# Split fp32r products for the mix and pool stages, and full-height fp32r bias and mask products

## The diff under test

The stages mix and pool join `SPLIT_STAGES`: their 24 weight chunks are split by ScalarE and VectorE, their activations are kept as high and low parts (MIX_S, POOL_IN), and each plain product of 144 columns (128 in pool2 and pool3) becomes one of 288 (256) and one of 144 (128) columns, with a copy and a sum behind each slab. ple, swa, fox, proj and group stay plain. The bias product of the fox scores runs over all 128 rows, with BIAS cleared first by GpSimd, and the causal mask becomes an fp32r product with SLOPE[:, 0, :] (0.5 times the identity) and a mask of twice the size.

```diff
-SPLIT_STAGES = ("misc", "kb", "qb", "qa", "vb", "gate", "up", "down", "out")
+SPLIT_STAGES = ("misc", "kb", "qb", "qa", "vb", "gate", "mix", "up", "down", "pool", "out")
 MISC = CHUNKS["misc"]
...
         XTOK = at("XTOK", 128 * K, [P, 4, D])
+        MIX_S = at("MIX_S", 128 * K, [P, KT_D, 2, T], F32R)
         PLE_IN = at("PLE_IN", 128 * K, [P, KT_D, T])
...
         ACT_A = at("ACT_A", o, [P, KT_D, 2, T], F32R)
-        POOL_IN = at("POOL_IN", o, [P, KT_D, T])
-        Y, Y_LOW = at("Y", o + 4608, [P, KT_D, OWN]), at("Y_LOW", o + 4608, [P, KT_D, OWN], F32R)
+        POOL_IN = at("POOL_IN", o, [P, KT_D, 2, T], F32R)
+        Y, Y_LOW = at("Y", 96 * K, [P, KT_D, OWN]), at("Y_LOW", 96 * K, [P, KT_D, OWN], F32R)
         o += 9216
...
         CONST = at("CONST", o, [P, N_CONST])
-        IDENT, CAUSAL, TRIS, TRIN, ONES = (CONST[:, P * i:P * i + P] for i in range(5))
-        CAUSALH, FOLD = CONST[:, 5 * P:5 * P + T], CONST[:, 5 * P + T:N_CONST]
+        IDENT, TRIS, TRIN, ONES = (CONST[:, P * i:P * i + P] for i in range(4))
+        FOLD = CONST[:, 4 * P:N_CONST]
         o += 4 * N_CONST
-        N_CONSTR = 2 * BAND + TILES * P + HEADS + P
+        N_CONSTR = 2 * BAND + TILES * P + HEADS + P + P + T
         CONSTR, CONSTR_RAW = at("CONSTR", o, [P, N_CONSTR], F32R), at("CONSTR_RAW", o, [P, N_CONSTR])
...
         SEL = CONSTR[:, 2 * BAND + TILES * P:2 * BAND + TILES * P + HEADS]
-        SEL_HALO = CONSTR[:, 2 * BAND + TILES * P + HEADS:N_CONSTR]
+        SEL_HALO = CONSTR[:, 2 * BAND + TILES * P + HEADS:2 * BAND + TILES * P + HEADS + P]
+
+        CAUSAL, CAUSALH = CONSTR[:, N_CONSTR - P - T:N_CONSTR - T], CONSTR[:, N_CONSTR - T:N_CONSTR]
         o += 4 * N_CONSTR
...
         made = signal("made", [("hid", s) for s in range(8)] + [("pooled", 1)] + [("y", k) for k in range(KT_D)])
-        split_keys = [("mlp", k) for k in range(KT_D)] + [("hid", s) for s in range(8)]
+        split_keys = [("mix", 0), ("mix", 1)] + [("mlp", k) for k in range(KT_D)] + [("hid", s) for s in range(8)]
+        split_keys += [(n, k) for n in ("pool",) for k in range(KT_D)]
         a_high, a_low = signal("a_high", split_keys), signal("a_low", split_keys)
-        input_set = signal("input_set", [(n, k) for n in ("ple", "pool") for k in range(KT_D)])
+        input_set = signal("input_set", [("ple", k) for k in range(KT_D)])
         squares = [(n, i) for n in ("mlp", "ple") for i in range(2)] + [(n, i) for i in range(2) for n in ("final", "pool")]
...
             elif name.startswith("mix"):
-                moves[name] = MIX, lambda k: mixed.of(k // 4)
+                moves[name] = MIX_S, lambda k: a_low.of("mix", k // 4)
             elif name.startswith("up"):
...
             elif name.startswith("pool"):
-                moves[name] = POOL_IN, lambda k: input_set.of("pool", k)
+                moves[name] = POOL_IN, lambda k: a_low.of("pool", k)
             elif name.startswith("group"):
...
         second_banks = {n for i, n in enumerate(SLABS[SLABS.index("fox0"):]) if i % 2 == 0}
+
+        def span(name):
+            return OWN if name in own_only else T
...
-                            mv = tile[:, k, :, :].rearrange("p a t -> p (a t)")
-                            both, low_o = PS[:, b0 + b, 0:2 * T], PS[:, b0 + b, 0:T]
+                            n = span(name)
+                            mv = tile[:, k, :, T - n:T]
+                            both, low_o = PS[:, b0 + b, 0:2 * n].rearrange("p (a t) -> p a t", a=2), PS[:, b0 + b, 0:n]
                             high, low = part(HIGH, c, kk, P * b, P * b + P), part(LOW, c, kk, P * b, P * b + P)
...
                                 pe.matmul(both, high, mv, start=first, stop=False)
-                                ins = pe.matmul(low_o, low, mv[:, 0:T], start=False, stop=False)
+                                ins = pe.matmul(low_o, low, mv[:, 0, :], start=False, stop=False)
                             else:
-                                pe.matmul(low_o, low, mv[:, 0:T], start=False, stop=False)
+                                pe.matmul(low_o, low, mv[:, 0, :], start=False, stop=False)
                                 ins = pe.matmul(both, high, mv, start=False, stop=True)
...
                             w, kt = P * (b % 2) + 2 * P * (b // 2), 4 * s + 2 * (b // 2) + kk
-                        mv = tile[:, kt, HALO:T] if name in ("pool2", "pool3") else tile[:, kt, :]
+                        mv = tile[:, kt, :]
                         ins = pe.matmul(PS[:, b0 + b, 0:mv.shape[1]], part(RAW, c, kk, w, w + P), mv, start=first, stop=final)
...
                         pe.matmul(o, QS_LOW[:, n, :], KS[n % len(KS)][:, tok], start=False, stop=False)
-                        sel = SEL[0:40, n:n + 1].to_broadcast([40, P])
+                        sel = SEL[:, n:n + 1].to_broadcast([P, P])
                     else:
                         halo_scores("fox", o, lambda j: KT[:, j, tok])
-                        sel = SEL_HALO[0:40, :]
+                        sel = SEL_HALO
                     if half:
                         cols, mask = (slice(512 - OWN, 512), CAUSAL) if n < HEADS else (slice(512 - T, 512), CAUSALH)
-                        pe.matmul(PS[:, 5, cols], IDENT, mask, start=False, stop=False)
-                    ins = pe.matmul(o, sel, BIAS[0:40, tok], start=False, stop=True)
+                        pe.matmul(PS[:, 5, cols], SLOPE[:, 0, :], mask, start=False, stop=False)
+                    ins = pe.matmul(o, sel, BIAS[:, tok], start=False, stop=True)
                 ins.then_inc(*scored["fox"].up(n))
...
                 for k in range(4 * half, 4 * half + 4):
+                    if name.startswith(SPLIT_STAGES):
+                        high(tile[:, k, 0, :], H[:, k, :], ready(k), name, k, scale=gain[:, k:k + 1])
+                        continue
                     on.wait_ge(*ready(k))
...
                 b = banks_of(name)
-                copy(tmp(name)[:, :, :], PS[:, b:b + 4, T:2 * T]).then_inc(*slab_part.up(name))
+                n = span(name)
+                copy(tmp(name)[:, :, 0:n], PS[:, b:b + 4, n:2 * n]).then_inc(*slab_part.up(name))
...
             act.activation(FW[:, 3, :], FW[:, 2, :], ACT.Ln).then_inc(*log_act.up("ln"))
+            on.wait_ge(*bias_clear.of())
             on.wait_ge(*c_masked.of())
...
                         load_table(ACT.Sigmoid, 0)
-                if name.startswith(("up", "down")):
+                if name.startswith(("mix", "up", "down", "pool")):
                     low_part(name)
+                if name == "fox0":
+                    high(MIX_S[:, blocks(0), 0, :], MIX[:, blocks(0), :], mixed.of(0), "mix", 0)
+                elif name == "fox1":
+                    high(MIX_S[:, blocks(1), 0, :], MIX[:, blocks(1), :], mixed.of(1), "mix", 1)
                 if name.startswith("mix"):
...
+            def low_inputs(name, tile, half, gain):
+
+                for k in range(4 * half, 4 * half + 4):
+                    on.wait_ge(*a_high.of(name, k))
+                    dve.scalar_tensor_tensor(out=tile[:, k, 1, :], in0=H[:, k, :], scalar=gain[:, k:k + 1],
+                                             in1=tile[:, k, 0, :].bitcast(F32), op0=ALU.mult, op1=ALU.subtract).then_inc(*a_low.up(name, k))
+
             def add_up(name):
...
                 on.wait_ge(*slab_part.of(name))
-                b, v = banks_of(name), tmp(name)[:, :, :]
-                dve.tensor_tensor(v, PS[:, b:b + 4, 0:T], v, ALU.add).then_inc(*slab_sum.up(name))
+                n = span(name)
+                b, v = banks_of(name), tmp(name)[:, :, 0:n]
+                dve.tensor_tensor(v, PS[:, b:b + 4, 0:n], v, ALU.add).then_inc(*slab_sum.up(name))
                 on.wait_ge(*slab_sum.of(name))
...
             def u_scale(half):
-                u, b0 = U[:, blocks(half), :], banks_of(f"pool{half}")
+                u = U[:, blocks(half), :]
                 on.wait_ge(*pool_scale.of())
-                dve.tensor_tensor(u, PS[:, b0:b0 + 4, 0:T], per_token(SCALE[:, :]), ALU.mult).then_inc(*u_scaled.up(half))
+                dve.tensor_tensor(u, tmp(f"pool{half}")[:, :, :], per_token(SCALE[:, :]), ALU.mult).then_inc(*u_scaled.up(half))
                 on.wait_ge(*u_scaled.of(half))
...
                     dve.tensor_tensor(m, m, v, ALU.add).then_inc(*mixed.up(s))
+                    on.wait_ge(*mixed.of(s))
+                    low(MIX_S[:, blocks(s), :, :], m, "mix", s)
                 elif name.startswith("mix"):
                     on.wait_ge(*h_in.of())
-                    dve.tensor_tensor(h, h, sums, ALU.add).then_inc(*h_added.up("mix", s))
-                    for k in range(4 * s, 4 * s + 4):
-                        on.wait_ge(*a_high.of("mlp", k))
-                        dve.scalar_tensor_tensor(out=ACT_A[:, k, 1, :], in0=H[:, k, :], scalar=vec["g_mlp"][:, k:k + 1],
```

(30 more changed lines are left out.)

## What the kernel has to compute

```python
def first_block(x, p, g_mix, w_in, b_forget, swa_sinks, w_br_swa, w_br_fox, w_mix_out,
              g_mlp, w_ff1, w_ff2, g_ple, w_ple_gate, w_ple_proj, g_final):
    h = x                                        # (1, 1024, 1024) fp32, DEPTH = 1
    for i in range(DEPTH):
        u = rms_norm(h, g_mix[i])
        z = u @ w_in[i]
        q_a, k_a, v_a, q_b, k_b, v_b, f_b, gate_logits = jnp.split(z, SPLIT_POINTS, axis=-1)
        y_a = sliding_window_attention(q_a, k_a, v_a, swa_sinks[i]) @ w_br_swa[i]
        y_b = forgetting_attention(q_b, k_b, v_b, f_b + b_forget[i]) @ w_br_fox[i]
        gates = jax.nn.sigmoid(gate_logits).reshape(B, S, N_BRANCH, D_MODEL)
        mixed = gates[:, :, 0] * y_a + gates[:, :, 1] * y_b
        h = h + mixed @ w_mix_out[i]                               # stage mix
        u = rms_norm(h, g_mlp[i])
        h = h + jnp.square(jax.nn.relu(u @ w_ff1[i])) @ w_ff2[i]   # up, down
        ple_gate = jax.nn.sigmoid(rms_norm(h, g_ple[i]) @ w_ple_gate[i])   # ple
        h = h + ple_gate * (p[i] @ w_ple_proj[i])                  # proj
    return rms_norm(h, g_final)

def pool_mixer(h, in_w, group_w, group_b, scale, out_w):           # h: the normed rows
    u, gate = jnp.split(h @ in_w, 2, axis=-1)                      # pool0, pool1 | pool2, pool3
    ug = u.reshape(b, s, POOL_GROUPS, POOL_GROUP_DIM)
    pooled = jnp.stack([trailing_mean(ug[:, :, g], w) for g, w in enumerate((2, 4, 8, 16))], axis=2) - ug
    mixed = jnp.einsum('bsgc,gcd->bsgd', pooled, group_w) + group_b    # group0, group1
    y = mixed.reshape(b, s, POOL_WIDTH) * scale * jax.nn.silu(gate)
    return y @ out_w                                               # out0, out1

# forgetting_attention, for every block of 128 queries:
#   s = q k / 8 + c_q - c_k, with c the running sum of log_sigmoid(f);  -inf where k_pos > q_pos
#   out = softmax(s) v
# result: rms_norm_2(first + pool_mixer(rms_norm_2(first, norm_w_2), ...), final_norm_w_2)
```

## The kernel as it stood

| | |
|---|---|
| time, median of 3 runs | 479.99 us (478.95 to 480.42) |
| the profiled execution | 485.05 us, span of its slowest core 482.6 us, mean granted clock 0.944 |
| cores | 479.3 to 482.6 us, clocks 0.937 to 0.949 |
| busy on the slowest core | TensorE 470.0 us (97%), VectorE 276.8 (57%), ScalarE 231.5 (48%), GpSimd 52.7 (11%) |
| chain that ended last | TensorE 80%, DMA 7%, issue 6%, VectorE 3%, ScalarE 2% |
| mix products | 255.9 to 274.1 us |
| up products | 274.1 to 338.7 us |
| pool products | 420.9 to 460.2 us (group0 among them) |
| TensorE clock, 252 to 254, 254 to 256 us | 1.00, 0.82 |
| TensorE clock and records, 278 to 282, 286 to 290, 290 to 294 us | 0.81 and 30, 0.91 and 33, 1.00 and 35 |
| VectorE busy, 424 to 430, 430 to 436, 442 to 448 us | 2.57, 3.59, 5.86 of 6 us |
| fox bias product (40 x 512), other fp32r product (128 x 512) | 493 ns, 413 ns |

### One profiled run, no edit

One profiled execution on the slowest core, in us unless ns is written; L12 is line 12 of the kernel. 1 busy time (PEld: TensorE's weight loads), 2 busy tenths in 40 slices (PEclk: granted clock), 3 DMA queues, 4 the chain that ended last, 5 costly groups with the idle time before them and its releaser, 6 DMA issues.

```text
span 482.6 us, 7535 instructions; the slowest of 8 cores (479.3 to 482.6 us)
## 1 busy us (share of the span) xinstructions
PE 470.0 (97%) x3201; PEld 420.8 (87%) x3201; DVE 276.8 (57%) x394; ACT 231.5 (48%) x345; POOL 52.7 (11%) x50
## 2 busy tenths in 40 slices
PE   6999899999999999999999999999999999999995
PEld 3778788977777688888899999999999999999994
DVE  2740077845211495964321789988866753657672
ACT  4734612454332765644240676766654732551361
POOL 0023310000030111443100000000000000005200
PEclk8988899999999999999998899999999999888889
DMA  7969504840001734343758879979888888677761
GB/s 219 325 197 315 175 0 138 249 139 0 1 0 43 220 111 128 112 137 126 215 170 253 239 236 273 276 259 274 276 266 274 244 262 272 224 211 213 237 213 43
DMA packets 25536, 91.26 MB, mean 189 GB/s; under 512 B 3016, under 2 KB 3032, under 8 KB 25376
## 3 DMA queue, kind: packets, MB, share of 16 engines
q1 hardware_dynamic: 23472, 83.40, 55.5%
q0 software_dynamic: 1888, 7.35, 5.3%
q10 hardware_dynamic: 144, 0.04, 0.1%
HBM read 90.26 MB, written 0.52 MB: 188 GB/s over the span
## 4 chain that ended last, share of the span: by engine, by line
PE 80%; DMA 7%; issue 6%; DVE 3%; ACT 2%; POOL 1%; POOLq 0%; SPq 0%; DVEq 0%
PE PS L463 22%; PE PS L474 16%; PE PS L464 8%; PE PS L440 5%; PE PS L442 5%; PE PS L441 5%; DMA XTOK<-in_xtok 4%; DMA XRAW<-in_xt 3%; PE PS L467 2%; PE PS L705 2%; PE PS L717 2%; PE PS L697 2%; PE PS L639 1%; PE PS L688 1%; DVE WIN L1332 1%
## 5 line engine op out<-in xcount | busy, mean ns | idle before, releaser
L1025 DVE TENSOR_TENSOR LOW<-RAW,HIGH 128x1024 fp32r<-128x1024 f32 (+1 forms) x108 | 132.5, 1247 | 33.4 <-ACT HIGH L772 33.0
L772 ACT ACTIVATE HIGH<-RAW 128x1024 fp32r<-128x1024 f32 (+1 forms) x108 | 110.6, 1039 | 60.1 <-DMA RAW<-in_w 59.4
L463 PE MATMUL PS<-ACT_A,HIGH 128*128 128x288 f32 x392 | 99.3, 342 | 0.0
L464 PE MATMUL PS<-ACT_A,LOW 128*128 128x144 f32 x392 | 90.1, 230 | 0.0
L464 PEld LDWEIGHTS PS<-ACT_A,LOW 128*128 128x128 f32 x392 | 75.4, 192 | 0.0
L463 PEld LDWEIGHTS PS<-ACT_A,HIGH 128*128 128x128 f32 x392 | 74.2, 189 | 1.3 <-issue 0.9
L463 PE MATMUL PS<-HID,HIGH 128*128 128x288 f32 x248 | 60.8, 339 | 0.8 <-DVE LOW L1025 0.7
L464 PE MATMUL PS<-HID,LOW 128*128 128x144 f32 x248 | 56.9, 229 | 0.0
L463 PEld LDWEIGHTS PS<-HID,HIGH 128*128 128x128 f32 x248 | 46.6, 188 | 1.1 <-DVE LOW L1025 1.1
L464 PEld LDWEIGHTS PS<-HID,LOW 128*128 128x128 f32 x248 | 47.4, 191 | 0.0
L1183 DVE TENSOR_REDUCE SM<-PS 128x1 f32<-128x384 f32 (+1 forms) x18 | 16.0, 889 | 43.4 <-PE PS L621 29.7
(11 more groups left out here) (244 smaller groups left out, 752.8 us busy)
## 6 DMA issues: line engine op xcount, KB each, us to landing
RAW<-in_w SPq DMA_DIRECT2D x148, 512.0 KB, 4.9
XTOK<-in_xtok POOLq DMA_DIRECT2D x8, 512.0 KB, 8.5
XRAW<-in_xt SPq DMA_DIRECT2D x7, 512.0 KB, 12.4
RAW<-in_misc SPq DMA_DIRECT2D x4, 264.0 KB, 10.2
CONSTR_RAW<-in_constr POOLq DMA_DIRECT2D x1, 1028.0 KB, 11.5
H<-in_xt POOLq DMA_DIRECT2D x1, 576.0 KB, 8.2
XRAW<-in_xt SPq DMA_DIRECT2D x2, 256.0 KB, 6.1
GAIN_OUT<-in_gain_out POOLq DMA_DIRECT2D x1, 512.0 KB, 6.4
```

Of the source, the lines that this page charges most:

```text
L463: pe.matmul(both, high, mv, start=first, stop=False)
L464: ins = pe.matmul(low_o, low, mv[:, 0:T], start=False, stop=False)
L772: return act.activation(dst, src, ACT.Copy, **more)
L1025: return dve.tensor_tensor(dst, src, hi.bitcast(F32), ALU.subtract)
```

## A guess before measuring

TensorE was taken to bound the kernel where the change acts. Pool +19 us, mix near zero, less 2 for fox products, 1 for the tail's clock and 3 for gaps gave +13: 493 us, range 484 to 501.

## Timing with the edit

Run time went up by 5.2%.

The changed kernel is slower: the ratio of its time to that of the kernel before is 1.0522 (95% interval 1.0482 to 1.0563), 505 us against 480 us. The median of its first four runs as they came, 527.74 us, is not used, since in three of them some cores ran at a lower clock than the rest. The profiled execution has a span of 504.0 us on its slowest core, core 0.

What follows compares the result with a forecast made beforehand.

Steps and rivals of the forecast that it cites:

- TensorE as the bound: Where the change acts, TensorE was said to be busy all the time, at clock 0.81 in the plain stretches.
- the saving: Mix and pool: 192 products made faster as split pairs, 3 to 7 us of TensorE time saved.
- the forecast's upper figure: Upper end, 7 us, of the TensorE time saved over 192 products of mix and pool.
- The price in pool: Pool stages: weight splits on ScalarE and VectorE stand ahead of the blocks that everything waits for, together +19 us.
- gaps: Deduction from the summed delays for gaps that the forecast had counted too strictly, 3 us.
- the tail's clock: Deduction for TensorE's clock in the tail of the kernel, 1 us.
- The list of places: Pool delays: sigmoid +4.9, before final norm's reductions +2.3, mean +3, second root and pool1's window +2.6, pool2's scaling +3.8, rest +2.5.
- Mix and up: Mix0 waits about 4 us for splits and MIX_S, against its savings and up's possible clock of 1.00: near zero.
- Bias and mask: Fox stage: full-height bias and fp32r mask products (493 ns at 40 rows against 413) give perhaps 2 us.
- The strongest way to the other side: Splits mostly fit into VectorE's idle time, so the TensorE saving shows: about 470 us; chance of faster 0.12.

## Review

### Why the prediction failed: the direction was right, the size half of it

**The main cause.** The changed kernel took 1.0522 of the time before (25 us more) because the weight splits of the pool stages stand in the programs of ScalarE and VectorE ahead of the work that everything waits for. With only the pool stages made plain again the kernel took 476.3 us, 0.9882 of before, so the pool split alone costs 6.40%, 30.7 us. (Each ratio is to the kernel before timed beside the run, 478 to 482 us; differences of ratios are given in us of 480.) With the same splits cut to 64 of 1024 columns it took 1.0194 of before (15.7 us less than the change), with full splits only moved (ScalarE rounds a chunk ahead of its squares and copies, VectorE makes the second root ahead of the split) 1.0384 (6.6 us less), with both 1.0056 (22.4 us less). TensorE, busy all the time there before the change, was busy for 4.93 of 12 us at the start of pool. The traces say the same. Time from the start of ple1's last product to the end, on the eight cores:

| kernel | median, us | lowest and highest |
|---|---|---|
| before | 61.6 | 60.8 to 62.0 |
| changed, pool plain again | 56.8 | 56.7 to 57.7 |
| changed | 86.9 | 86.6 to 87.5 |
| changed, pool splits of 64 columns | 71.6 | 69.8 to 73.1 |
| changed, splits moved | 78.6 | 78.4 to 79.9 |
| changed, both | 63.5 | 62.7 to 64.7 |
| changed, products of zeros in TensorE's gaps | 85.9 | 85.3 to 87.6 |

**TensorE as the bound, and the saving.** The prediction put 3 to 7 us on the 192 faster products of mix and pool, though its sum took only mix's share off. A pair in pool did start 0.24 us after the one before it at clock 1.00, as forecast, but TensorE no longer set the pace: it waited 8.5, 4.2, 3.4 and 3.2 us for VectorE in the pool stages. The saving there was worth nothing. Most of it was no property of the split either: with mix and pool plain and the new bias and mask, at clock 1.00, the 64 plain products of mix ran from 249.8 to 265.4 us, 0.244 us each, as long as a split pair; the forecast's upper figure had compared a plain product at 0.81 with a pair at 1.00.

**The price in pool is the term that failed.** It was forecast as +19 us and then cut by 3 for gaps and 1 for the tail's clock, so +15; it measured 30.7. Milestones on the slowest cores (before core 5, after core 0), with the running sum that the prediction's terms give:

| start of | before, us | after, us | later by | forecast |
|---|---|---|---|---|
| ScalarE's sigmoid of ple1 | 421.71 | 426.69 | 5.0 | 4.9 |
| reductions for the final norm | 425.35 | 434.88 | 9.5 | 7.2 |
| mean of the final norm | 429.49 | 440.35 | 10.9 | 10.2 |
| second root (reciprocal) | 435.50 | 450.88 | 15.4 | 11.5 |
| pool1's scaling | 441.37 | 459.99 | 18.6 | 12.8 |
| pool2's scaling | 449.94 | 472.84 | 22.9 | 16.6 |
| pool3's scaling | 461.41 | 484.13 | 22.7 | 19.1 |

Three of these in the kernel before (timeline of VectorE, core 5):

```profile
425.35 2.36 DVE L1077 TENSOR_REDUCE SQR<-SQ 128x144 f32<-128x576 f32 x2 [1.36 <-ACT SQ L799]
429.49 0.31 DVE L1058 TENSOR_SCALAR MEAN<-PS 128x144 f32<-128x144 f32 x1 [1.78 <-PE PS L506]
...
435.50 1.05 DVE L1064 RECIPROCAL ROOT<-SROOT 128x144 f32<-128x144 f32 x1 [0.39 <-ACT SROOT L841]
```

The list of places was right. What failed is the size put on each later split: its duration alone (1.04 + 1.25 us) was charged, not the wait ahead of it. The split before the reductions stood idle for 3.59 us, as its HIGH came after ScalarE's squares and copies; the one before the second root stood idle for 2.85 us, as ScalarE's HIGH came after its own root and a table load of 1.28 us. Moving just these splits gave back 6.6 us by the ratios and 8.3 us in the table above, which shows the term. The three before pool1's scaling took 4.90 us, not 3.7, and a sum of 0.74 us came with them. GpSimd was at work meanwhile (9.91 of 15 us from 450 to 465), and where it was idle three splits took 3.48 us; whether GpSimd is the cause, no run tried. The 3 us taken off for gaps had no row behind it. One such gap was there, 1.78 us of idle time before the mean, where +3.0 was forecast and +1.3 came, but at pool3's scaling the sum of +19.1 was 3.6 us too small before anything was taken off.

The agreement on the first line is luck. ScalarE ended ple0's block 1.9 us earlier than before the change (418.5 against 420.4 us), and the sum had left out two reductions, 2.25 us, that stand between VectorE's first split and the other three.

Two things more had been left out. The last of ple1's products began 3.5 us earlier than before (417.4 against 420.9 us), and VectorE could not use it, so counted from there every milestone is 3.5 us later still. And plain pool itself depends on TensorE's clock: 61.6 us in the table above with the clock at 0.81 (the trace of the kernel before), 56.8 with it at 1.00 (pool plain again), which agrees with an estimate of 4.6 us, 128 plain products at 0.28 or 0.244 us each. With pool split, ScalarE and VectorE set the pace and this gain of 4.8 us is lost too.

The Trainium skill, "TensorE: Matmul & The Clock Gate", section "Step-by-step: what each phase is for", says that TensorE "is the *only* engine that reorders". The trace agrees for VectorE: its reductions, with their squares ready at 417.3 us, did not pass the split that waited until 419.50.

**Mix and up, forecast as near zero.** The mix split alone cost 0.74%, 3.6 us, between the kernels with it (476.2 to 476.3 us) and without it (470.9 to 474.7). In the trace of the change TensorE waited 2.9 us for MIX_S and 2.5 us in up0 for the low inputs on core 0; behind the second gap its clock was 0.77, then 0.50 from 278 to 282 us, where the forecast had thought 1.00 possible. The low clock is not what made mix dear: on core 3, at clock 1.00 from 250 to 258 and from 272 to 290 us, mix and up took 85.6 us, against a median of 82.0 with mix plain.

**Bias and mask, forecast as -2 us.** Alone they made the kernel 1.92% faster (0.9808 of before, interval 0.9758 to 0.9858), 9.2 us. The forecast went by the durations of the two products (493 against 413 ns), and not by the time from each start to the next. In the trace the seven products of a head shrank from 2.28 to 1.51 us, 6.9 us in 9 heads: 0.33 us at the two bias products, 0.27 at the mask, and 0.17 at the 512-column products next to the 40-row ones, which had been slow too. The other 2 us are within the interval and are not explained. This miss and that in pool go opposite ways, which is luck: with -9 us here the forecast would have been 486 us, further from the 505 measured. Put together, -2, 0 and +15 us were forecast and -9.2, +3.6 and +30.7 measured.

**The strongest way to the other side** was that the splits fit into VectorE's idle time, 470 us. They do not: that idle time was largely waits inside the chain, and the blocks behind the splits start late by 5 to 23 us.

**A clock at half speed** looked like a cause: it was 0.50 (the lower level, 1.2 GHz) behind several of the gaps. With products of zeros in the gaps the clock was 1.00 in most of the same stretch and the ratio 1.0481 against 1.0522: 2 us, within the intervals. In the traces the median core then took 1.0 us less behind ple1 (85.9 against 86.9) and 0.8 us less in mix and up (86.1 against 86.9). So the low clock follows from the gaps, and some 2 us are what holding it up gave back. It is no exact price, as the added products take time on TensorE themselves and the clock still fell to 0.72 and 0.60 in two windows.

Taken off one after another, the parts of the change are -1.92% for bias and mask, +0.74% for mix and +6.40% for pool; that they add up to +5.22% follows from taking them so, and no other order was timed. What the last 8.4 us of pool consist of (four sums, four copies, eight low inputs, the short splits, splits that were not moved) was not taken apart.

### What to carry to other kernels

Work added to an engine that looks half idle is to be placed in its program and followed milestone by milestone: charge a new instruction with the wait in front of it (what its producer has to do first, a table load included), not only with its duration, and charge everything that stands behind it. A faster product is worth something only as long as its operands come as fast; before splitting weights for it, put the splits where both helper engines are free, then count again. A change of three parts is best timed in parts: here one part gained 9.2 us and another lost 30.7.

### What the runs showed of the hardware

A product over 40 rows cost more than one over 128: 512 columns over 40 rows took 493 ns, over 128 rows a median of 442 ns, and the full-height 512-column product that follows it dropped from 0.50 to 0.39 us when the 40-row one was made full height. From start to start the 40-row product took 0.42 us ahead of a head's transposes, the full-height one 0.23. The Trainium skill, "TensorE: Matmul & The Clock Gate", section "LDWEIGHTS (loading the stationary operand)", says that a weight load of 32 rows takes as long as one of 128; the trace agrees, 182 ns for 40 rows and 188 for 128, so the difference is not in the load. Which property of the 40-row product causes it was not tried.

TensorE's clock was at its lower level (0.50, 1.2 GHz) from 430 to 433 us of the changed kernel, after TensorE had stood idle from 426.3 to 429.4 us. An idle time as long, from 417.7 to 420.8 us, was followed by 1.00 up to 427 us. With products of zeros put into the gaps the clock was 1.00 from 428 to 434 us.

Splits on VectorE were longer while GpSimd worked: three took 4.90 us then and 3.48 otherwise, and three of 64 columns 1.47 and 0.49 us. That GpSimd is the cause was not tested.
